# Pairing two heads in a latent-attention kernel so that their rotary logits share TensorE's rows

**Trace summary.** How to read it: one execution, slowest core, us unless ns; L and a number is a source line. 1 busy time by engine, 2 the same in 40 slices (tenths; PEclk the granted TensorE clock), 3 DMA queues, 4 the chain that set the end, 5 groups by cost and what they waited for, 6 DMA issues and landing times.

```text
span 3129.8 us, 36840 instructions
## 1 busy us (share of the span) xinstructions
PE 2933.3 (94%) x12790; PEld 2237.5 (71%) x12798; DVE 1585.3 (51%) x2378; ACT 923.8 (30%) x1619; POOL 1224.3 (39%) x575
## 2 busy tenths in 40 slices
PE   6999989998998999997999899999879999899999
PEld 3788866776675888765766688777657768688787
DVE  6444335895455444247265555425734453555326
ACT  3211013333433111023255233302345550333202
POOL 0455443342142555433421355544321113455544
PEclk9999999999999999998999899999989999999999
DMA  4522322211112222321221122232211102222332
GB/s 149 114 94 94 93 82 69 75 64 58 54 48 78 92 93 92 93 84 54 98 81 62 63 94 94 91 94 85 84 38 37 36 33 81 74 94 94 90 98 95
DMA packets 78114, 249.84 MB, mean 80 GB/s; under 512 B 8792, under 2 KB 15320, under 8 KB 77880
## 3 DMA queue, kind: packets, MB, share of 16 engines
q1 hardware_dynamic: 64800, 229.74, 22.5%
q10 hardware_dynamic: 13208, 18.71, 2.3%
HBM read 238.32 MB, written 9.96 MB: 79 GB/s over the span
## 4 chain that ended last, share of the span: by engine, by line
PE 79%; DVE 9%; issue 6%; ACT 3%; POOL 2%; ACTq 0%; DVEq 0%; DMA 0%; SPq 0%; POOLq 0%
PE ps L304 22%; PE ps L305 22%; PE ps L306 22%; POOL w_lo L298 2%; PE ps L3199 1%; PE ps L3242 1%; PE ps L3220 1%; PE ps L3221 1%; DVE tmp L482 1%; DVE tmp L1149 1%; PE ps L2722 1%; DVE bsel L2346 1%; PE ps L2707 1%; PE ps L1329 1%; PE ps L3230 1%
## 5 line engine op out<-in xcount | busy, mean ns | idle before, releaser
L298 POOL TENSOR_TENSOR w_lo<-raw,w_hi 128x1024 fp32r<-128x1024 f32 (+1 forms) x438 | 1041.3, 2378 | 1664.5 <-DVE w_hi L291 1664.5
L304 PE MATMUL ps<-xh,w_hi 128*128 128x512 f32 x2152 | 884.3, 411 | 54.9 <-DVE xl L787 13.3
L305 PE MATMUL ps<-xl,w_hi 128*128 128x512 f32 x2152 | 856.8, 398 | 0.0
L306 PE MATMUL ps<-xh,w_lo 128*128 128x512 f32 x2152 | 856.1, 398 | 0.0
L291 DVE CAST w_hi<-raw 128x1024 fp32r<-128x1024 f32 (+1 forms) x438 | 345.3, 788 | 992.4 <-PE ps L306 929.8
L304 PEld LDWEIGHTS ps<-xh,w_hi 128*128 128x128 f32 x2152 | 407.9, 190 | 194.3 <-issue 54.5
L305 PEld LDWEIGHTS ps<-xl,w_hi 128*128 128x128 f32 x2152 | 408.3, 190 | 100.9 <-issue 9.4
L306 PEld LDWEIGHTS ps<-xh,w_lo 128*128 128x128 f32 x2152 | 407.5, 189 | 100.0
L304 PE MATMUL ps<-ah,w_hi 128*128 128x512 f32 x704 | 281.0, 399 | 10.3 <-POOL w_lo L298 10.3
L305 PE MATMUL ps<-al,w_hi 128*128 128x512 f32 x704 | 280.3, 398 | 0.0
L306 PE MATMUL ps<-ah,w_lo 128*128 128x512 f32 x704 | 280.2, 398 | 0.0
(11 more groups left out here) (415 smaller groups left out, 3861.6 us busy)
## 6 DMA issues: line engine op xcount, KB each, us to landing
raw<-in_ffn_up SPq DMA_DIRECT2D x90, 512.0 KB, 3.3
raw<-in_conv_up SPq DMA_DIRECT2D x88, 512.0 KB, 3.2
raw<-in_ffn_down SPq DMA_DIRECT2D x32, 512.0 KB, 3.5
raw<-in_conv_down SPq DMA_DIRECT2D x32, 512.0 KB, 3.5
raw<-in_merge SPq DMA_DIRECT2D x24, 512.0 KB, 3.2
raw<-in_ple_gate SPq DMA_DIRECT2D x24, 512.0 KB, 3.2
raw<-in_diff SPq DMA_DIRECT2D x24, 512.0 KB, 3.2
raw<-in_mla SPq DMA_DIRECT2D x20, 512.0 KB, 3.2
```

What stands on the lines that cost most here:

```text
L298: pool.tensor_tensor(self.w_lo[s][:, 0:n], self.raw[r][:, 0:n], self.w_hi[s][:, 0:n].bitcast(F32), ALU.subtract).then_inc(self.sem["slot_s ...
L304: pe.matmul(out, wh, xh, start=start, stop=False)
L305: pe.matmul(out, wh, xl, start=False, stop=False)
L306: return pe.matmul(out, wl, xh, start=False, stop=stop)
```

**Old kernel.**

- median of 3 runs: 3131.46 us (3127.25 to 3131.80)
- the profiled execution, its own time: 3131.62 us
- its span, first to last instruction: 3129.8 us
- mean granted TensorE clock: 0.975
- PE busy: 2933.3 us, 94%
- PEld busy: 2237.5 us, 71%
- DVE busy: 1585.3 us, 51%
- ACT busy: 923.8 us, 30%
- POOL busy: 1224.3 us, 39%

**Task.**

```python
def mla_attention(h, pos, w_dq, cq_norm, w_uq, q_nope_norm, q_pe_norm, w_o, k_nope, k_pe, v):
    ...
    def block(args):
        i, qn, qp = args
        sc = (jnp.einsum('bqhd,bkhd->bhqk', qn, k_nope)
              + jnp.einsum('bqhr,bkr->bhqk', qp, k_pe)).astype(jnp.float32) * scale
        sc = jnp.where(causal_mask(i, s), sc, NEG_INF)
        a = jax.nn.softmax(sc, axis=-1)
        return jnp.einsum('bhqk,bkhv->bqhv', a.astype(v.dtype), v)
```

**Patch.** Units of a pair alternate between the two heads: an even unit and the odd one after it are block b of the first and of the second head, b = 0 to 3. Both units' logits are issued together in the even step: two nope matmuls, then the two rotary ones, one on rows 0 to 63 and one on rows 64 to 127, then two masks. `kpe` becomes one tile without zero halves, and the two memsets that wrote the zeros go. Odd steps have no logits. Projections, the step of rotate, and the outputs of a head are placed anew. The first pair's Q1 is normalized ahead of the unit loop, and the first projection of pair 1 is issued ahead of logits(0).

```diff
-             ("cos", [P, T], F32), ("sin", [P, T], F32), ("kpe", [P, 2, T], F32), ("qpe", [P, 2, T], F32),
+             ("cos", [P, T], F32), ("sin", [P, T], F32), ("kpe", [P, T], F32), ("qpe", [P, 2, T], F32),
...
-        dve.memset(k.kpe[64:P, 0, :], 0.0).then_inc(k.sem["norm_out"], 1)
-        dve.memset(k.kpe[0:64, 1, :], 0.0).then_inc(k.sem["norm_out"], 1)
...
-    EVEN = {0: ("V0", "V1"), 1: ("V2", "V3"), 2: ("Q0",), 3: ("K0",), 4: ("PE",), 5: ("Q1",), 6: ("K1",)}
-    ODD = {0: ("Q0",), 1: ("K0",), 2: ("PE",), 4: ("Q1",), 5: ("K1",)}
-    ROT_UNIT = {True: 6, False: 4}
+    EVEN = {0: ("V0", "V1"), 1: ("V2", "V3"), 2: ("Q0", "K0"), 3: ("PE",), 4: ("Q1",), 5: ("K1",)}
+    ODD = {0: ("Q0",), 1: ("K0",), 2: ("PE",), 3: ("Q1",), 4: ("K1",)}
+    ROT_UNIT = {True: 5, False: 4}
...
# sum_squares
-        if name == {0: "K1", 1: "Q1"}[r % 2] and r:
+        if name == "K1" and r or name == "Q1" and not r:
             pe.wait_ge(*self.on("rope_made", 3 * r))
...
     def logits(self, pe, u):
+        k, (r, _, b) = self.k, self.parts(u)
+        n, own = P * (b + 1), slice(P * b, P * (b + 1))
+        banks = [k.ps[:, j, 0:n] for j in range(2)]
...
+        for j in range(2):
+            if u >= 2:
+                pe.wait_ge(*self.on("probs_raw", u - 2 + j))
+            pe.matmul(banks[j], k.mq[:, r % 2, j, own], k.mk[:, r % 2, j, 0:n], start=True, stop=False)
+        for j in range(2):
+            half = slice(64 * j, 64 * j + 64)
+            pe.matmul(banks[j], k.qpe[half, r % 2, own], k.kpe[half, 0:n], start=False, stop=False)
+        for j in range(2):
+            pe.matmul(k.ps[:, j, own], k.ident_b, k.causal_b, start=False, stop=True).then_inc(k.sem["logits"], 1)
...
# tensor
         self.rotate(pe, 0, "Q0")
+        self.sum_squares(pe, 0, "Q1")
         for u in range(self.UNITS):
             r, at = u // 8 + 1, u % 8
-            self.logits(pe, u)
             if u == 0:
-                self.sum_squares(pe, 0, "Q1")
+                self.project(pe, 1, "Q0")
+            if u % 2 == 0:
+                self.logits(pe, u)
...
# scalar
+            if u >= 10 and u % 8 in (2, 3):
+                self.output_hi(act, 2 * (r - 2) + u % 2)
             self.exp(act, u)
...
-            if u >= 6 and u % 4 == 2:
-                self.output_hi(act, u // 4 - 1)
...
# vector
-            self.row_max(dve, u)
-            if u >= 1:
+            if u >= 1 and u % 2 == 0:
                 self.normalize(dve, u - 1)
-            if u >= 7 and u % 4 == 3:
-                self.output_lo(dve, u // 4 - 1)
+            if u % 2 == 0:
+                self.row_max(dve, u)
+                self.row_max(dve, u + 1)
+            else:
+                self.normalize(dve, u - 1)
+            if u >= 10 and u % 8 in (2, 3):
+                self.output_lo(dve, 2 * (r - 2) + u % 2)
```

More of the change, by code:

```diff
@@ L2363, in plan @@
                           evacuated=range(7), norm_sq=range(7), norm_sum=range(3), norm_log=range(3), norm_rstd=range(3),
-                          scaled=range(6), x_hi=range(6), x_lo=range(6), norm_out=range(7), rope_rot=[0],
+                          scaled=range(6), x_hi=range(6), x_lo=range(6), norm_out=range(2, 7), rope_rot=[0],
                           rope_step=range(19))
@@ L2588, in vector @@
             own = slice(64 * j, 64 * j + 64)
-            dve.tensor_tensor(k.kpe[own, j, :], plain[own, :], k.sq[1][own, :], ALU.add).then_inc(k.sem["norm_out"], 1)
+            dve.tensor_tensor(k.kpe[own, :], plain[own, :], k.sq[1][own, :], ALU.add).then_inc(k.sem["norm_out"], 1)
     def low(self, pool, n, dst, src, hi):
@@ L3206, in rotate, with parts @@
         pe.matmul(k.ps[:, 7, :], k.rot, k.qpe[:, r % 2, :], start=True, stop=True).then_inc(k.sem["rope_rot"], 1)
+    def parts(self, u):
+        return u // 8, u % 2, u % 8 // 2
     def logits(self, pe, u):
-        k, r, j, b = self.k, u // 8, u // 4 % 2, u % 4
+        k, (r, _, b) = self.k, self.parts(u)
+        n, own = P * (b + 1), slice(P * b, P * (b + 1))
+        banks = [k.ps[:, j, 0:n] for j in range(2)]
         if b == 0:
[L3211 to L3222, removed]
+            for j in range(2):
+                pe.wait_ge(*self.on("norm_out", self.normed[(r, f"Q{j}")]))
+                pe.wait_ge(*self.on("norm_out", self.normed[(r, f"K{j}")]))
+            pe.wait_ge(*self.on("rope_made", 3 * r + 2))
+        for j in range(2):
[5 more added lines that the diff above has]
+            pe.matmul(banks[j], k.qpe[half, r % 2, own], k.kpe[half, 0:n], start=False, stop=False)
+        for j in range(2):
+            pe.matmul(k.ps[:, j, own], k.ident_b, k.causal_b, start=False, stop=True).then_inc(k.sem["logits"], 1)
     def turn(self, pe, u):
-        k, b = self.k, u % 4
+        k, (_, _, b) = self.k, self.parts(u)
         pe.wait_ge(*self.on("probs", u))
@@ L3278, in tensor @@
             if r < self.PAIRS and at == self.ROT_UNIT[r % 2 == 0]:
-                self.rotate(pe, r, "Q1" if r % 2 == 0 else "PE")
+                self.rotate(pe, r, "Q1")
     def square(self, act, r, name):
@@ L3310, in exp @@
     def exp(self, act, u):
[L3311 removed]
+        k, n = self.k, P * (self.parts(u)[2] + 1)
         act.wait_ge(*self.on("row_min", u))
@@ L3382, in row_max @@
         dve.wait_ge(*self.on("logits", u))
-        dve.tensor_reduce(k.small[:, c:c + 1], k.ps[:, u % 2, 0:P * (u % 4 + 1)], AX.X, ALU.max, negate=True
+        dve.tensor_reduce(k.small[:, c:c + 1], k.ps[:, u % 2, 0:P * (self.parts(u)[2] + 1)], AX.X, ALU.max, negate=True
                           ).then_inc(k.sem["row_min"], 1)
@@ L3409, in vector @@
         self.rope(dve, 0)
+        self.norm_out(dve, 0, "Q1")
         at_slot = 3
@@ L3494, in scalar @@
         heads.turned_out(act, u - 1)
+        heads.output_hi(act, 14)
         heads.output_hi(act, 15)
@@ L3506, in vector @@
         k.round_hi(dve, self.w, 0, 3)
+        heads.output_lo(dve, 14)
         heads.output_lo(dve, 15)
```

23 lines of the change are left out of this document (10 added, 13 removed).

**After the run.** Change in run time: +0.47%.

The changed kernel takes **3145.44 us** (median of 6 runs, 3143.3 to 3146.59), the kernel before 3130.89 beside it (6 runs, 3127.25 to 3132.26). The ratio is 1.0047, with a 95% interval of 1.0034 to 1.006. The forecast was 3144 and slower.

What follows compares the result with a forecast made beforehand. PE was taken as the bound, busy 245.4 of 247.9 us, by what it issues plus its waits. 3131.6 - 7.6 (rotary gain) + 20.9 (holes) - 0.8 (start) = 3144.1, so 3144 us, 0.4% slower; range 3129 to 3154.

Steps and rivals of the forecast that it cites:

- The gain: Rotary logits on PE as 64-row halves: 7.6 us saved, bounds 6 to 9.
- the halves would give twice: Rival on rotary logits: two row tiles run at twice the rate, gain 17.2, time 3134.5; chance 0.07.
- they don't run together: Rival on rotary halves: no overlap in these banks, gain gone, entry cost left, 3155; chance 0.04.
- Steps 6 to 7, odd: PE's turn(5) waits for bank 2, since ACT does turned_out(4) behind exp(6): hole 1.4 us in odd rounds.
- Steps 4 to 5, odd: K1's sum on PE waits for bank 7, freed by rope's sine part in DVE's queue: hole 1.3 us.
- Step 3, even: Two sums follow each other behind ACT's queue: hole 1.2 us, then 0.6 before PE's projection, in even rounds.
- Step 5, even: Q1's sum follows its projection after only 0.44 of turn and values and waits for the square: hole 0.5 us.
- Steps 6 to 7, even: ACT also does K1's rstd before turned_out(4), so PE's turn(5) waits: hole 1.9 us in even rounds.
- The hole before the next pair: Even rounds' old hole of 0.67 us (0.84 with tail) before the next pair, expected to go.
- Start and last eight units: Start: net -0.8 us, bounds -3 and +1; last eight units: difference 0, with 1.5 either way.
- Clock: Rival: holes at steps 5 and 7 drop PE to 1.2 GHz in seven rounds, +12 us, 3156; chance 0.09.
- Covered holes: Rival: banks 2 and 7 come free before PE arrives, a quarter of 20.9 us left, 3128; chance 0.16.

Runs made afterwards that it cites:

- full rows: Changed kernel with both rotary matmuls of a pair on all 128 rows against a zero-half kpe: 3151.09 us, 1.006.
- round_hi late: Against the kernel of all orders: DVE does K1's round_hi in step 6 behind row maxima and norm_out(K1), PE's old order in step 5: 3128.55 us, 0.9988.
- Q0's sum is early: Changed kernel with Q0's sum of squares and rstd moved from step 3 to the end of step 2 in even rounds: 3142.26 us, 1.0035.
- rope's tail late: Changed kernel with rope's cosine product and sum behind the row maxima of step 6 in even rounds: 3140.61 us, 1.0027.
- all orders: Changed kernel with turned_out, Q0's and K1's sums, rope, step 5's turn and values, and pair 1's Q0 square all moved earlier: 3133.48 us, 1.0008.
- round-late kernel on full rows: The kernel with round_hi late, but both rotary matmuls on all 128 rows against zero halves: 3133.8 us, 1.0004.
- single logits: Changed kernel with full-row rotary matmuls and each unit's logits in its own step again, new head order and tables kept: 3147.67 us, 1.0047.

**Why the prediction was right, and where it was off.**

**The gain** of 7.6 us was 7.8 in the rows. Between kernels that differ in nothing else the stage is 7.6 us longer on full rows in the changed order, where a shorter hole and one more stretch at 1.2 GHz nearly cancel, and 5.9 with round_hi late, or 7.6 with my estimate of 1.7 for the stretch at 1.2 GHz. That the halves would give twice is out: 1.06 us per pair at 512 keys, and 26.7 us in all where half of 34.5 would be 17.2. The Trainium skill (TensorEngine Tiling (Array Packing), Theoretical Speedup) gives up to 2x for two row tiles; this kernel's pair of float32 matmuls runs 1.72 / 1.06 = 1.6 times as fast at 512 keys. That they don't run together is out as well.

**Steps 6 to 7, odd:** 1.4 forecast, 1.39 measured, and by its own mechanism, since ACT's order alone brings it to 0.39. **Steps 4 to 5, odd:** 1.3 forecast, 1.26 measured, on the sine part as written. **Step 3, even:** 1.2 and 0.6 forecast, 1.12 and 0.52 measured, and the first goes when Q0's sum is early. **Step 5, even:** 0.5 forecast, 0.41 measured; but before, a hole of 0.32 stood in each even round that I had not taken off.

**Steps 6 to 7, even: the mis-sized term.** 1.9 forecast, 2.83 measured. The prediction let row_max(6) start 0.26 after its mask and looked only at ACT; DVE was taken to be through with rope. It was not: the cosine product took 2.28 us beside POOL's split, and row_max started at 1.38. The sentence that POOL is busy only 40 of 248 us priced the split by POOL's own time, and not by what it does to DVE. Three rounds make 2.8 us.

The trace of the kernel before had it already. All three even rounds show the same cosine product at 2.17 or 2.18 us (0.68 in the other five), and a row maximum that starts 1.9 us after its mask at 2383.93. These are the rows that lie between the two of the earlier trace rows:

```profile
2382.30 2.35 POOL L298 TENSOR_TENSOR w_lo<-raw,w_hi 128x1024 fp32r<-128x1024 f32 x1 [9.55 <-DVE w_hi L291]
...
2383.02 2.17 DVE L3376 TENSOR_TENSOR qpe<-qpe,cos 128x512 f32<-128x512 f32 x1
...
2385.22 0.69 DVE L3378 TENSOR_TENSOR qpe<-qpe,rope 128x512 f32<-128x512 f32 x1
2385.83 0.68 DVE L3383 TENSOR_REDUCE small<-ps 128x1 f32<-128x512 f32 x1
```

The hole before the next pair, which the prediction took off as one that goes, is the end of this chain: logits wait for rope's sum. The question that was not asked is why rope ends so late there.

With rope's tail late 1.1 of each even hole came back. In odd rounds the same delay (2.46 us) lies in step 5, where row_max has no logits to wait for, and costs nothing there: row_max(6) starts 0.27 after its mask.

**Start and last eight units:** -0.8 forecast, -0.8 measured; 0 forecast, -0.15 measured. **Clock:** the rival wanted 1.2 GHz in each round and 12 us. It happened once, after one of three like waits, for about 1.5 us. **Covered holes:** the rival named ACT taking turned_out(4) first as the place that decides; made so, the kernel is 7 us faster than the changed one, and it took the sums' and DVE's orders besides to come under the kernel before. **Rounds:** from a 512-key mask to the same of the next pair an odd round was forecast 1.7 longer and an even one 2.4; measured are 2.0 and 2.2, where each interval begins with the last hole of the round before it.

The forecast of 3144.1 lies 1.3 us under the median, and its terms, +12.5 us, 1.5 under what the stage gained. That this is so close is in part luck: the +2.8 of the even rounds and +1.5 of the clock are partly offset by the 0.32 per even round not taken off (-1.0), by the smaller holes (0.08 to 0.09 each in even rounds, up to 0.04 in odd ones, -1.0 in all) and by 0.2 each for the gain and the last eight units; the account itself is open by 0.4.

**What to carry to other kernels.**

A change that takes work from the bounding engine is to be priced with the cover that this work gave: here 7.8 us of matmuls went, and the new order around them opened 21.7 us of waits. Separate logits alone did not close them (3147.67 us); with rope's tail out of row_max's way as well they did (3128.45). Every wait is found by walking each in-order queue behind the moved step, and the walk needs the durations that hold beside the other engines' work, not those alone. If an order still leaves a stall, ask which operation starts the neighbour that causes it. Moving the victim can hand the delay to the next in the queue, as in the kernel of all orders; moving the cause does not end the collision either, but can put it where nothing is waited for.

**What the runs showed of the hardware that I had not expected.**

**DVE beside POOL.** POOL's split (SBUF to SBUF, two inputs, 2.35 us) and DVE share something exclusive. The cosine product (SBUF times SBUF, 0.68 us alone) takes 2.17 to 2.46 us when issued during it, and a normalize's scaling (SBUF to SBUF, 0.35 to 0.49 alone by width) up to 2.64. The cosine product ends 0.55 us after POOL does (at 2384.42 where POOL ends at 2383.87), a scaling 0.1 to 0.3 us. Sine part, row_max and norm_out, which read PSUM, keep their 0.69, 0.69 and 0.75 us; the sine part at 2381.53 runs inside POOL's time. None of this stands in the view of waits, since a held operation shows as busy: in the window of the earlier trace rows DVE's busy time rose from 118.1 to 132.6 us with twelve instructions fewer. The Trainium skill (SBUF — State Buffer, section SBUF: two separate sides) tells of a port pair that DVE and GpSimd hold exclusively, for a DVE operation with two SBUF inputs (beside a GpSimd one that reads SBUF) or in a two-port mode, and says that the later one blocks until the first is through. The rows agree: the products issued later wait, and don't share. The scaling has only one tensor input from SBUF, so by that page it would have to be in such a mode; no row shows the mode.

**The clock after a wait.** A stretch of 3.4 us at 1.2 GHz followed holes of 2.83 us in one of three rounds, and one of 1.84 us in the round-late kernel. It didn't follow the same holes in the other two rounds, nor the hole of 1.9 us at the same unit in the round-late kernel on full rows. Full rows had it after two of three holes of 2.28 us, single logits after two of four of 2.4. It costs 1.5 to 1.7 us each time, so that differences of this size between two profiled runs aren't to be read as the orders' own.
